# Delta recursion: one product per head pair in place of two per head

## The chip, the cores and the metric

One core of one Trainium2 chip runs the whole program. The metric is the device time of one launch in microseconds; the median of three runs is compared.

## The reference

One inference step of a two-layer decoder, for a prompt of 512 tokens and for 8 sequences that get 4 new tokens each. Each layer projects the normed rows once, and the columns go to three token mixers (spatial gating, windowed attention with 6 heads, gated delta recursion with 6 heads of 64); then an output projection, a residual, and a mixture of 32 experts. All of it is float32. The change touches the delta recursion of the prompt, which goes in chunks of 64 tokens, one state of 64x64 per head:

```
def step(s, inp):                      # s: (head, key dim, value dim)
    uu, ww, aa, qd, kd, gt = inp       # of one chunk of 64 tokens
    u_p = uu - einsum('bhcd,bhde->bhce', ww, s)
    o = einsum('bhcd,bhde->bhce', qd, s) + einsum('bhij,bhje->bhie', aa, u_p)
    s = gt[..., None, None] * s + einsum('bhcd,bhce->bhde', kd, u_p)
    return s, o
```

`uu` and `ww` come from a triangular solve inside the chunk, `qd` are the queries times their decay, `kd` the keys times theirs, `aa` is the masked query-key product.

## The kernel before

The prompt's 512 rows are four tiles of 128 tokens (t = 0 to 3), and each tile holds two chunks of 64 (c = 0 and 64); a fifth tile holds the 32 rows of the sampled sequences and has code of its own. Both layers run the same code, written out, so the recursion step occurs 4 x 2 x 2 = 16 times.

Every engine has its own instruction stream, and the streams meet in semaphores. The results of TensorE (PE) go into eight banks of PSUM. `schedule()` (line 172) writes down the order of all products of a layer as two lists of jobs: those that ScalarE (ACT) fetches from PSUM and those that VectorE (DVE) fetches. Each list rotates over four banks. Before PE writes job n it waits until job n - 4 of the list has been fetched (`job`), and it waits for a fetched result with `after`. VectorE waits for a filled bank with `get` and reports a fetched one with `kept`. `then` makes VectorE wait for its own last result.

`delta_tile` (line 1107) is PE's side of one tile, `delta_vec` (line 1769) VectorE's. For a tile they work out the decays, the transposes, the triangular inverse (a chain of products with evacuations between, L1119), then `u`, `w` transposed (`wT`, two jobs that ScalarE copies to `ET_`, L1012) and the decayed queries transposed (`qdT`, which VectorE copies to the first half of `KQ_`, L1810). `KQ_` holds earlier in the tile the transposed scaled keys and queries, 3 head pairs x 2 x 128 columns. Between these steps `side` puts pieces of the windowed attention of the prompt (points 0 to 14), on PE, ScalarE and VectorE alike.

Then come the two recursion steps. The transposed operands stand with two heads above each other in the 128 partitions; in `state` (128 x 384) head h has its 64 columns at 64h and only its own half of the partitions, the other half is zero. PE's order in one step:

- L1218, job `wS`: w times state, for each head a matmul of 128x64 weights and 64 columns, into partitions c to c + 63 of its bank.
- L1224, first half of job `o`: decayed queries times state, six more matmuls of that shape.
- a wait for VectorE's `u - wS` (L1842), which is written to `N_`.
- L1229, job `S`: decayed keys times `N_`, the addition to the state.
- L1233, second half of job `o`: the intra-chunk product, accumulated onto the bank of L1224.
- `side(12)` or `side(14)`, then a wait for the updated state.

VectorE, beside it: L1842 after `wS`; L1843, the state times its decay; L1847, two additions that update the state; L1850, the copy of `o` from PSUM to `O_`; the side work. In the trace each float32 matmul is two pairs of LDWEIGHTS and MATMUL, so six matmuls are x12.

Behind the four tiles stand the fifth tile, the attention of the sampled sequences against their cache, the output projection, the routing and the experts, whose weights SyncE streams in.

Of the kernel before, what the change touches and what calls it, by code (L numbers as in the profile page):

```python
# [171 lines left out]
def schedule():  # L172

    a, v = [], []
    a.append(("tapsT",))
    for t in range(NT):
        v += [("norm1", t, 0), ("norm1", t, 1)]
    for i in range(NCT + 2):
        if i < NCT:
            a += ([("convR", i // 3)] if i % 3 == 0 else []) + [("convP", i), ("convS", i)]  # L180
        if i >= 2:
            v += [("qkvP", i - 2), ("qkvS", i - 2)]
    v += [("tail", i) for i in range(3)]
    for piece in "ABC":
        for t in range(NT):
            a += [(piece, t, 0), (piece, t, 1)]
    v += [("wsT",), ("rep",), ("ws4",)]
    v += [("gate", t) for t in range(NT)]
    for t in range(NT):
        def side(point, t=t):  # L190
            for n in beside(t, point):
                jobs = side_jobs(n)
                a.extend(jobs[0])
                v.extend(jobs[1])
        a += [("cg", t), ("D", t), ("DT", t)]
        v += [("qT", t), ("kT", t), ("bT", t)]
        if t < NP:
            side(0)
        v += [("AA", t), ("AT0", t), ("AT1", t)]
        if t < NP:  # L200
            side(1)
        a += [("N2", t)]
        v += [("N2T", t)]
        if t < NP:
            side(2)
            a += [("N4", t)]
            v += [("N4T", t)]
        v += [("M1", t)]
        if t < NP:
            side(3)  # L210
            a += [("N8", t)]
            v += [("M2", t)]
            side(4)
            v += [("M3", t)]
            side(5)
            for m, b in enumerate((32, 64)):
                a += [("T", t, b), ("Y", t, b)]
                side(6 + 2 * m)
                v += [("X", t, b)]
                side(7 + 2 * m)  # L220
        v += [("u", t)]
        a += [("wT", t, c) for c in range(2 if t < NP else 1)]
        v += [("qdT", t)]
        if t < NP:
            side(10)
            for c in range(2):
                v += [("wS", t, c), ("S", t, c), ("o", t, c)]
                side(12 + 2 * c)
        else:
            v += [("wS4",), ("wST",), ("o4",)] + [("S4", g) for g in range(3)]  # L230
    for G in range(2):
        for g in range(3):
            a += [("kd", G, b, g) for b in range(4)]
            a += [("kr", G, b, g) for b in range(4)]
        v += [("sd", G), ("sr", G), ("sn", G)]
        v += [("ov", 0)] if G else []
        v += [("pd", G), ("pr", G), ("pn", G)]
    v += [("oT", 0), ("ov", 1), ("oT", 1)]
    for t in range(NT):
        a += [("mixT", t, 0), ("mixT", t, 1)]  # L240
    for i, t in enumerate(OUT_ORDER):
        u = OUT_ORDER[i - 1]
        v += [("out", 0, t)]
        if i >= 1:
            v += [("norm2", u, 0), ("norm2", u, 1)]
        if i == NT - 1:
            v += [("rank", 0)]
        v += [("out", 1, t)]
        if i == NT - 1:
            v += [("list", 0)]  # L250
        if i >= 1:
            v += [("logit", u)]
    t = OUT_ORDER[-1]
    v += [("norm2", t, 0), ("norm2", t, 1), ("logit", t), ("rank", 1), ("list", 1)]
    return a, v


def build(nc, ins, outs, consts_at, h_rows, y_rows):
    c_dram = ins["consts"]
    ctx = ExitStack()  # L260
    with ctx:
# [192 lines left out]
        class Signals:  # L454

            def __init__(self, L):
                self.layer = L

                def signal(name):
                    return ctx.enter_context(nc.semaphore(f"{name}_{L}"))  # L460
# [18 lines left out]
                self.delta_in = signal("delta_in")  # L479
                self.delta_w = signal("delta_w")  # L480
                self.delta_state = signal("delta_state")
                self.expand_ready = signal("expand_ready")
                self.keys_used = signal("keys_used")
                self.sprob_asked = signal("sprob_asked")
# [41 lines left out]
        def hd(ap, n=CH):  # L526
            return ap.rearrange("p (h n) -> p h n", h=n)
# [319 lines left out]
        def _(act):  # L847
# [34 lines left out]
            for L in range(DEPTH):  # L882
# [94 lines left out]
                for t in range(NT):  # L977
# [18 lines left out]
                    if t < NP:  # L996
                        side(t, 2)
                        out(("N4", t), N4_)
                        side(t, 3)
                        out(("N8", t), N2_)  # L1000
                        side(t, 4)
                        if t:
                            root(o_ss)
                        side(t, 5)
                        for m, b in enumerate((32, 64)):
                            out(("T", t, b), T_)
                            out(("Y", t, b), Y_)
                            side(t, 6 + 2 * m)
                            side(t, 7 + 2 * m)
                        for c in range(2):  # L1010
                            bank = get(("wT", t, c))
                            act.activation(hd(ET_, 3)[:, :, 64 * c:64 * c + 64], hd(bank[:, 0:3 * 64], 3), ACT.Copy).then_inc(s.act_drained, 1)  # L1012
                        for point in (10, 12, 14):
                            side(t, point)
                    else:
                        bank = get(("wT", t, 0))
                        root(o_ss)
                        act.activation(ET_[:, 0:192].rearrange("p (g n) -> p g n", g=3)[:, :, 0:NS],
                                       bank[:, 0:3 * NS].rearrange("p (g n) -> p g n", g=3), ACT.Copy).then_inc(s.act_drained, 1)
# [87 lines left out]
        def delta_tile(pe, s, t, job, after, tr, side):  # L1107
# [103 lines left out]
            after(("wT", t, len(chunks) - 1))  # L1211
            if prompt:
                for ci, c in enumerate(chunks):
                    def state_of(h):
                        return state[:, 64 * h:64 * h + 64]
                    bank, done = job(("wS", t, ci))
                    for h in range(CH):
                        mm = pe.matmul(bank[c:c + 64, 64 * h:64 * h + 64],  # L1218
                                       ET_[:, 128 * (h // 2) + c:128 * (h // 2) + c + 64],
                                       state_of(h), start=True, stop=True)  # L1220
                    mm.then_inc(done, 1)
                    o_bank, o_done = job(("o", t, ci))
                    for h in range(CH):
                        pe.matmul(o_bank[c:c + 64, 64 * h:64 * h + 64], KQ_[:, 128 * (h // 2) + c:128 * (h // 2) + c + 64],  # L1224
                                  state_of(h), start=h == 0, stop=False)
                    after(("wS", t, ci))
                    bank, done = job(("S", t, ci))
                    for h in range(CH):
                        mm = pe.matmul(bank[64 * (h % 2):64 * (h % 2) + 64, 64 * h:64 * h + 64],  # L1229
                                       kd_[c:c + 64, 64 * h:64 * h + 64], N_[c:c + 64, 64 * h:64 * h + 64], start=True, stop=True)  # L1230
                    mm.then_inc(done, 1)
                    for h in range(CH):
                        mm = pe.matmul(o_bank[c:c + 64, 64 * h:64 * h + 64], aT_[c:c + 64, 64 * h:64 * h + 64],  # L1233
                                       N_[c:c + 64, 64 * h:64 * h + 64], start=False, stop=h == CH - 1)
                    mm.then_inc(o_done, 1)
                    side(12 + 2 * ci)
                    after(("S", t, ci))
                return
# [530 lines left out]
        def delta_vec(dve, s, t, then, get, kept, inv_root, side):  # L1769
# [64 lines left out]
                delta_norm(dve, s, t - 1, then, inv_root)  # L1834
            copy(("u", t), E_[0:r])
            if prompt:
                copy(("qdT", t), KQ_[:, 0:CW])
                side(10)
                for ci in range(2):
                    c = slice(64 * ci, 64 * ci + 64)  # L1840
                    bank = get(("wS", t, ci))
                    kept(dve.tensor_tensor(N_[c, :], E_[c, :], bank[c, 0:CW], ALU.subtract))  # L1842
                    then(dve.tensor_tensor(hd(Sg_), hd(state), inner(ex_cg[:, 12 + 6 * ci:18 + 6 * ci], 64), ALU.mult))  # L1843
                    bank = get(("S", t, ci))
                    for hh in range(2):
                        p = slice(64 * hh, 64 * hh + 64)
                        ins = dve.tensor_tensor(hd(state[p, :])[:, hh::2, :], hd(Sg_[p, :])[:, hh::2, :], hd(bank[p, 0:CW])[:, hh::2, :], ALU.add)  # L1847
                    kept(ins, ("S", t, ci))
                    bank = get(("o", t, ci))
                    kept(dve.tensor_copy(O_[c, :], bank[c, 0:CW]))  # L1850
                    side(12 + 2 * ci)
            else:
                bank = get(("qdT", t))
# [506 lines left out]
```

## Time and profile before

| | |
|---|---|
| median of 3 runs | 1858.31 us (1849.74 to 1858.53) |
| profiled execution, span | 1860.5 us, mean granted TensorE clock 0.896 |
| PE | 1548.5 us busy (83%), 12952 matmul passes |
| weight loads | 1018.5 us (55%) |
| VectorE | 625.8 us (34%) |
| ScalarE | 400.1 us (22%) |
| GpSimd | 147.8 us (8%) |
| DMA | 337.22 MB, mean 181 GB/s |

The profile is of one execution, and its own time is its span; the runs have no profile. PE, VectorE and the others are engines, and a busy PE is not PE at its peak. PEclk is the share of the TensorE clock that was granted: 1.0 is 2.4 GHz, 0.5 is 1.2 GHz, and a mean between them tells how long each of the two levels lasted. A line such as L1224 is line 1224 of the kernel before.

### The profile page before, as it was taken

The page shows a single profiled execution, that of the slowest core. Times are in us where ns is not written, and L with a number is a line of the kernel's source. Part 1 is how long each engine was busy: PE and PEld are TensorE (multiplying, and loading weights), DVE is VectorE, ACT ScalarE, POOL GpSimd, SP SyncE. Part 2 cuts the span into 40 slices and gives each one's busy share as a digit, 9 for nine tenths or more (in the row PEclk, how much of TensorE's full clock was granted, in tenths as well). Part 3 has the DMA queues.
Part 4 walks back from the last instruction along what each step waited for, and adds up shares of the span by engine and source line. Part 5 has one row for each costly group of instructions (what it writes and reads, how often), then busy time and mean ns, then how long its engine had stood idle before and what let it go on. Part 6 is the DMA issues. An engine that isn't in the chain of part 4 may idle for free. (4 is left out here: it accounts for less than half of the span.)

```text
span 1860.5 us, 31290 instructions
## 1 busy us (share of the span) xinstructions
PE 1548.5 (83%) x12952; PEld 1018.5 (55%) x12952; DVE 625.8 (34%) x1625; ACT 400.1 (22%) x967; POOL 147.8 (8%) x185
## 2 busy tenths in 40 slices
PE   6999978887979798788389999788879797988782
PEld 3475656776545554445244765666765454554451
DVE  2442245665322311111244431556653133110114
ACT  4212032231511111111222211233215111111112
POOL 0000000000000122221000000000000001222210
PEclk9999898897889799999789999888868897999996
DMA  7140120002691599999700410200026826999994
GB/s 287 47 147 2 59 97 2 1 2 80 199 351 68 212 381 392 396 399 400 270 31 17 148 61 6 91 1 2 2 80 225 324 94 226 387 387 398 400 396 185
DMA packets 107115, 337.22 MB, mean 181 GB/s; under 512 B 33660, under 2 KB 57468, under 8 KB 82284
## 3 DMA queue, kind: packets, MB, share of 16 engines
q1 hardware_dynamic: 87708, 305.80, 44.0%
q0 software_dynamic: 12464, 25.92, 4.0%
q10 hardware_dynamic: 6816, 3.67, 0.7%
q8 instruction: 97, 1.59, 0.3%
q14 instruction: 30, 0.25, 0.0%
HBM read 313.25 MB, written 37.80 MB: 189 GB/s over the span
## 5 line engine op out<-in xcount | busy, mean ns | idle before, releaser
L1659 PE MATMUL bank<-ring,proj_raw 128*64 128x256 f32 x1536 | 198.9, 413 | 47.2 <-DMA ring<-in_w 45.5
L1403 PE MATMUL bank<-ring,hT_raw 128*128 128x384 f32 (+2 forms) x768 | 229.3, 462 | 0.0
L1403 PEld LDWEIGHTS bank<-ring,hT_raw 128*128 128x128 f32 x768 | 149.0, 195 | 78.0 <-issue 4.8
L1659 PEld LDWEIGHTS bank<-ring,proj_raw 128*64 128x64 f32 x1536 | 125.2, 143 | 106.2 <-issue 60.0
L2302 DVE TENSOR_TENSOR qkv_raw<-qkv_raw,bank 128x128 f32<-128x128 f32 x64 | 18.4, 287 | 431.1 <-ACT qkv_raw L1073 431.1
L1340 PE MATMUL bank<-hT_raw,ring 128*128 128x512 f32 x288 | 128.7, 600 | 0.0
L1564 PE MATMUL bank<-ring,hT_raw 128*128 128x512 f32 x256 | 113.6, 596 | 0.0
L825 POOL DMA_INDIRECT proj_raw<-h_rows,idx x64 | 60.9, 952 | 656.5 <-DVE idx L1952 385.2
L1119 PE MATMUL bank<-work 64*64 64x64 f32 (+1 forms) x1608 | 71.8, 253 | 37.6 <-DVE work L1804 26.2
L1679 PE MATMUL bank<-ring,proj_raw 128*64 128x512 f32 x384 | 92.9, 604 | 1.3 <-issue 1.3
L1119 PEld LDWEIGHTS bank<-work 64*64 64x64 f32 (+1 forms) x1608 | 65.4, 165 | 46.9 <-DVE work L1804 29.4
L1340 PEld LDWEIGHTS bank<-hT_raw,ring 128*128 128x128 f32 x288 | 53.8, 192 | 62.1 <-issue 61.1
L1293 PE MATMUL bank<-consts,proj_raw 128*128 128x128 f32 (+2 forms) x292 | 47.1, 296 | 47.6 <-DMA proj_raw<-in_c_conv_w 43.2
L1073 ACT ACTIVATE qkv_raw<-bank 128x128 f32<-128x128 f32 x64 | 17.7, 277 | 313.0 <-PE bank L1659 313.0
L1647 PEld LDWEIGHTS bank<-consts,proj_raw 64*128 64x128 f32 x512 | 61.3, 202 | 34.1 <-issue 34.1
L1659 PE MATMUL bank<-work,proj_raw 128*64 128x256 f32 x512 | 63.1, 398 | 19.5 <-DMA work<-in_w 18.3
L1647 PE MATMUL bank<-consts,proj_raw 64*128 64x64 f32 x512 | 70.1, 278 | 8.8 <-DMA proj_raw<-h_rows,idx 8.8
L1564 PEld LDWEIGHTS bank<-ring,hT_raw 128*128 128x128 f32 x256 | 47.4, 190 | 54.1 <-issue 54.0
L1293 PEld LDWEIGHTS bank<-consts,proj_raw 128*128 128x128 f32 (+2 forms) x292 | 38.5, 171 | 70.2 <-issue 48.8
L829 POOL DMA_INDIRECT y_rows<-proj_raw,idx x64 | 64.4, 1007 | 144.9 <-ACT proj_raw L1077 137.9
L1083 ACT ACTIVATE proj_raw<-bank 128x512 f32<-128x512 f32 x64 | 38.2, 597 | 165.8 <-PE bank L1679 165.8
L948 ACT ACTIVATE proj_raw<-bank 128x384 f32<-128x384 f32 (+2 forms) x48 | 21.5, 457 | 203.7 <-PE bank L1403 203.7
(323 smaller groups left out, 2157.8 us busy)
## 6 DMA issues: line engine op xcount, KB each, us to landing
ring<-in_w SPq DMA_DIRECT2D x144, 1024.0 KB, 23.6
work<-in_w SPq DMA_DIRECT2D x32, 1024.0 KB, 21.3
proj_raw<-in_w SPq DMA_DIRECT2D x16, 1024.0 KB, 29.8
ring<-in_w_in SPq DMA_DIRECT2D x10, 1536.0 KB, 16.8
ring<-in_cache_win_k SPq DMA_DIRECT2D x12, 768.0 KB, 5.8
ring<-in_cache_win_v SPq DMA_DIRECT2D x12, 768.0 KB, 6.5
ring<-in_w_out SPq DMA_DIRECT2D x4, 2048.0 KB, 16.7
proj_raw<-y_rows SPq DMA_DIRECT2D x16, 512.0 KB, 7.0
```

The lines of the kernel that those rows point to most:

```text
L825: pool.indirect_dma_start(rows_in[e % 3], None, h_rows[:, :], bass.IndirectOffsetOnAxis(list_x[0:CAP, e:e + 1], 0), bounds_check=2 * NTOK ...
L829: pool.indirect_dma_start(y_rows[:, :], bass.IndirectOffsetOnAxis(list_y[:, e:e + 1], 0), rows_out[e % 3], None, bounds_check=4 * NTOK - 1 ...
L948: act.activation(proj[0:ROWS[t], t, c:c + n], bank[0:ROWS[t], 0:n], ACT.Copy).then_inc(s.act_drained, 1)
L1083: act.activation(rows_out[k % 3], a_bank(A0 + 2 * k + 1)[:, :], ACT.Copy).then_inc(s.act_drained, 1)
L1119: mm = pe.matmul(bank[c:c + w, n * h:n * h + n], lhs(h, c), rhs(h, c), start=True, stop=True)
L1293: return pe.transpose(out, in_, ident[0:r, 0:r])
L1340: mm = pe.matmul(bank[:, 0:SEQ], w[:, k, :], hT[:, k, 0:SEQ], start=k == 0, stop=k == KT - 1)
L1403: mm = pe.matmul(bank[0:ROWS[t], 0:w.shape[2]], hT[:, k, 128 * t:128 * t + ROWS[t]], w[:, k, :], start=k == 0, stop=k == KT - 1)
L1564: mm = pe.matmul(bank[0:ROWS[t], :], hT[:, k, 128 * t:128 * t + ROWS[t]], w[:, k, :], start=k == 0, stop=k == KT - 1)
L1647: mm = pe.transpose(bank[:, CAP * c:CAP * c + CAP], rows_in[k % 3][:, c::KT], ident[0:CAP, 0:CAP])
L1659: mm = pe.matmul(bank[CAP * j:CAP * j + CAP, 0:256].rearrange("p (w f) -> p w f", w=2), rowsT[k % 2][:, CAP * c:CAP * c + CAP], w13[:, :, ...
L1679: mm = pe.matmul(bank[CAP * c:CAP * c + CAP, :], hidT[k % 2][:, CAP * j:CAP * j + CAP], w2[:, j, 512 * c:512 * c + 512], start=j == 0, sto ...
```

## The change

The job `wS` goes away. ScalarE writes the transposed w not to `ET_` but to `KQ_`, and VectorE writes the decayed queries beside it, so that each head pair has 256 columns: w of the first chunk, decayed queries of the first, decayed queries of the second, w of the second. For each chunk PE does one matmul per head pair, with 128 of these columns as weights and the 128 state columns of the pair, into all 128 partitions of the bank of `o`. For the first chunk w times state stands in partitions 0 to 63 and the queries' part in 64 to 127, for the second the other way round. VectorE subtracts from the half with w times state; the intra-chunk product is accumulated onto the other half, and L1850 copies from there. Two new semaphores, `state_read` (PE to VectorE) and `step_ready` (VectorE to PE), take the places of the job's. VectorE doesn't wait for its own copy of the decayed queries any more.

```diff
@@ schedule @@
-                v += [("wS", t, c), ("S", t, c), ("o", t, c)]
+                v += [("S", t, c), ("o", t, c)]
@@ scalar engine @@
-                            act.activation(hd(ET_, 3)[:, :, 64 * c:64 * c + 64], hd(bank[:, 0:3 * 64], 3), ACT.Copy).then_inc(s.act_drained, 1)
+                            act.activation(hd(KQ_, 3)[:, :, 192 * c:192 * c + 64], hd(bank[:, 0:3 * 64], 3), ACT.Copy).then_inc(s.act_drained, 1)
@@ delta_tile @@
-                    def state_of(h):
-                        return state[:, 64 * h:64 * h + 64]
-                    bank, done = job(("wS", t, ci))
-                    for h in range(CH):
-                        mm = pe.matmul(bank[c:c + 64, 64 * h:64 * h + 64],
-                                       ET_[:, 128 * (h // 2) + c:128 * (h // 2) + c + 64],
-                                       state_of(h), start=True, stop=True)
-                    mm.then_inc(done, 1)
                     o_bank, o_done = job(("o", t, ci))
-                    for h in range(CH):
-                        pe.matmul(o_bank[c:c + 64, 64 * h:64 * h + 64], KQ_[:, 128 * (h // 2) + c:128 * (h // 2) + c + 64],
-                                  state_of(h), start=h == 0, stop=False)
-                    after(("wS", t, ci))
+                    for gg in range(3):
+                        mm = pe.matmul(o_bank[:, 128 * gg:128 * gg + 128], KQ_[:, 256 * gg + 128 * ci:256 * gg + 128 * ci + 128],
+                                       state[:, 128 * gg:128 * gg + 128], start=gg == 0, stop=True, skip_group_check=True)
+                    mm.then_inc(s.state_read, 1)
+                    q = 64 - c
+                    pe.wait_ge(s.step_ready, 2 * t + ci + 1)
                     bank, done = job(("S", t, ci))
...
                     for h in range(CH):
-                        mm = pe.matmul(o_bank[c:c + 64, 64 * h:64 * h + 64], aT_[c:c + 64, 64 * h:64 * h + 64],
-                                       N_[c:c + 64, 64 * h:64 * h + 64], start=False, stop=h == CH - 1)
+                        mm = pe.matmul(o_bank[q:q + 64, 64 * h:64 * h + 64], aT_[c:c + 64, 64 * h:64 * h + 64],
+                                       N_[c:c + 64, 64 * h:64 * h + 64], start=False, stop=h == CH - 1, skip_group_check=True)
@@ delta_vec @@
-                copy(("qdT", t), KQ_[:, 0:CW])
+                bank = get(("qdT", t))
+                kept(dve.tensor_copy(hd(KQ_, 3)[:, :, 64:192], hd(bank[:, 0:CW], 3)))
                 side(10)
                 for ci in range(2):
-                    c = slice(64 * ci, 64 * ci + 64)
-                    bank = get(("wS", t, ci))
-                    kept(dve.tensor_tensor(N_[c, :], E_[c, :], bank[c, 0:CW], ALU.subtract))
+                    c, q = slice(64 * ci, 64 * ci + 64), slice(64 - 64 * ci, 128 - 64 * ci)
+                    dve.wait_ge(s.state_read, 2 * t + ci + 1)
+                    dve.tensor_tensor(N_[c, :], E_[c, :], v_bank(V_AT[("o", t, ci)])[c, 0:CW], ALU.subtract).then_inc(s.step_ready, 1)
...
-                    kept(dve.tensor_copy(O_[c, :], bank[c, 0:CW]))
+                    kept(dve.tensor_copy(O_[c, :], bank[q, 0:CW]))
```

## Rows read from the trace of the kernel before

**Rows 1.** Windows: busy us of PE, PEld, DVE, ACT, POOL; PEclk, DMA share, GB/s

```profile
600.00:905.00 305.00, 256.82 (x1699) 151.21 (x1698) 51.05 (x175) 40.25 (x107) 62.81 (x64) 0.94 0.92 355
1190.00:1366.00 176.00, 146.59 (x2121) 122.31 (x2118) 106.29 (x287) 49.54 (x123) 0.41 (x1) 0.84 0.03 6
270.00:443.00 173.00, 142.52 (x2160) 118.73 (x2156) 108.33 (x293) 51.62 (x130) 1.25 (x2) 0.89 0.03 7
```

**Rows 2.** Waits of SyncE's queue, 430 to 640 us: total, times, longest

```profile
SPq L724 <- PE bank L1512: 11.2, 1, 11.2
```

**Rows 3.** Chain that ended last, 1357 to 1366 us: start, us, what

```profile
1358.87 1.28 PE bank L1224 x12
...
1363.24 0.70 PE bank L1224 x12
```

**Rows 4.** Timeline of the last chunk: start, us, engine, line

```profile
1362.33 0.91 PE L1218 MATMUL bank<-state,ring 128*64 128x64 f32 x12
...
1363.07 0.86 PE L1224 MATMUL bank<-state,ring 128*64 128x64 f32 x12
1363.27 0.56 DVE L1842 TENSOR_TENSOR work<-ring,bank 64x384 f32<-64x384 f32 x1 [0.36 <-PE bank L1218]
...
1363.89 0.56 PE L1229 MATMUL bank<-work 64*64 64x64 f32 x12
```

**Rows 5.** Timeline of the first chunk of layer 1's second tile

```profile
336.45 0.55 DVE L1842 TENSOR_TENSOR work<-ring,bank 64x384 f32<-64x384 f32 x1
...
337.05 0.56 PE L1229 MATMUL bank<-work 64*64 64x64 f32 x12
```

**Rows 6.** Timeline of the first chunk of all

```profile
280.71 0.91 PE L1218 MATMUL bank<-state,ring 128*64 128x64 f32 x12 [2.52 <-DVE ring L1810]
...
281.73 0.55 DVE L1842 TENSOR_TENSOR work<-ring,bank 64x384 f32<-64x384 f32 x1 [1.07 <-PE bank L1218]
...
282.80 0.91 PE L1229 MATMUL bank<-work 64*64 64x64 f32 x12
```

**Rows 7.** Timeline of the last chunk but one

```profile
1357.32 1.54 PE L1218 MATMUL bank<-state,ring 128*64 128x64 f32 x12 [2.51 <-DVE ring L1810]
...
1358.97 0.55 DVE L1842 TENSOR_TENSOR work<-ring,bank 64x384 f32<-64x384 f32 x1 [1.71 <-PE bank L1218]
...
1360.08 0.59 PE L1229 MATMUL bank<-work 64*64 64x64 f32 x12
```

**Rows 8.** Timeline, 2.4 GHz: transposes and a side product

```profile
1349.97 0.55 PE L1293 MATMUL bank<-consts,hT_raw 128*128 128x128 f32 x3
...
1351.69 0.66 PE L1293 MATMUL bank<-consts,hT_raw 128*128 128x128 f32 x4
...
1352.18 0.78 PE L1434 MATMUL bank<-proj_raw,ring 128*128 128x64 f32 x6
```

**Rows 9.** Timeline, 1312 to 1330 us: transposes at 1.2 GHz, side product at 2.4

```profile
1317.67 1.49 PE L1293 MATMUL bank<-consts,qkv_raw 128*128 128x128 f32 x6
...
1323.99 0.48 PE L1444 MATMUL bank<-hT_raw 64*128 64x128 f32 x2
```

**Rows 10.** Lines by shape, DVE: busy us, mean ns, idle before

```profile
L1779 DVE COPY ring<-bank 128x384 f32<-128x384 f32 x8 | 4.5, 557 | 7.6 <-PE bank L1293 7.5
...
L1872 DVE COPY ring<-bank 32x384 f32<-32x384 f32 x2 | 1.1, 548 | 0.1
```

**Rows 11.** Timeline of layer 1's third tile, between its chunks

```profile
387.80 0.55 DVE L1850 COPY ring<-bank 64x384 f32<-64x384 f32 x1
...
389.49 0.91 PE L1218 MATMUL bank<-state,ring 128*64 128x64 f32 x12
```

**Rows 12.** Windows: first chunk of tile 0 to that of tile 1, both layers

```profile
280.60:335.40 54.80, 45.86 (x622) 37.05 (x622) 31.55 (x86) 15.84 (x39) 0.00 (x0) 0.81 0.01 2
1199.10:1256.90 57.80, 48.91 (x622) 39.34 (x622) 31.54 (x86) 15.84 (x39) 0.00 (x0) 0.76 0.01 1
```

**Rows 13.** Timeline of the first chunk of layer 1's fourth tile

```profile
432.96 0.91 PE L1218 MATMUL bank<-state,ring 128*64 128x64 f32 x12 [2.51 <-DVE ring L1810]
```

More of the change, by code:

```diff
@@ L481, in __init__ @@
                 self.delta_state = signal("delta_state")
+                self.state_read = signal("state_read")
+                self.step_ready = signal("step_ready")
                 self.expand_ready = signal("expand_ready")
```

## The prediction, made before the changed kernel was run

> **What bounds the kernel now.** I read the table of stages first. The prompt's part of the delta recursion lies in two stretches, 270 to 443 us and 1190 to 1366 us. DMA is 3% busy there, PE 142.52 of 173 us and 146.59 of 176 us, while the expert stretch behind it keeps the DMA engines at 0.92 of their time [rows 1]. A stretch like the recursion ends when its chain of dependent steps ends. What is saved there should reach the end, since the expert loads behind it are held by PE: the sync engine waits 11.2 us for the values product of the sample attention before it issues one of the first of them [rows 2]. That product comes after the recursion in PE's order. The page's chain reaches back only to 1348 us; that layer 1 behaves alike I take from the same order of work.
>
> Next I read the chain of waits inside the last recursion step, and then its timeline, because the two disagree. The chain books the products that the change takes out (L1224, decayed queries times state) at 0.70 us in one chunk and 1.28 us in another [rows 3]. The chain credits PE in its order of work, whoever waits. The timeline of the chunk at 1362.33 shows who does: L1218 (w times state) takes 0.91 us, VectorE's subtraction (L1842) starts at 1363.27 and ends at 1363.83, and the state product (L1229), which needs its result, starts at 1363.89 [rows 4]. In between PE runs L1224, 0.86 us from 1363.07, its last pass begun before 1363.83. So L1224 lies under the subtraction, and L1229 starts 0.06 us behind VectorE. The first chunk of this kind says the same: subtraction to 337.00, L1229 at 337.05 [rows 5]. Eleven of the sixteen chunks (4 tiles, 2 chunks, 2 layers) look like that, all at the 2.4 GHz level.
>
> In the other five PE is at 1.2 GHz when L1224 runs, and there L1224 outlasts the subtraction: first of them 281.73 + 0.55 = 282.28 against a start of L1229 at 282.80 [rows 6], last 1359.52 against 1360.08 [rows 7]. The five gaps are 0.52, 0.45, 0.56, 0.62 and 0.56 us.
>
> **The change part by part.**
> *Removed: six L1218 and six L1224 matmuls a chunk (12 passes each in the trace, two to a matmul). Added: three matmuls of 128x128 weights and 128 columns, six passes.* Two questions: when may VectorE begin its subtraction, and when may L1229 begin.
>
> The second first. After the change nothing stands on PE between the product and L1229 but the wait for the subtraction. In the eleven chunks this wait already decides: gain 0. In the five, each gap shrinks to the 0.06 us that the others show: 0.46 + 0.39 + 0.50 + 0.56 + 0.50 = 2.41 us. VectorE's own next work (the scaling of the state, 0.55 us beside the product) ends before L1229's end plus its pipeline, so it doesn't become late in their place. What VectorE waited for before its subtraction was L1218, not L1224 (the releaser in rows 4, 6 and 7): with L1224 gone the subtraction doesn't start earlier.
>
> The first question is the length of the new product, a shape that the trace doesn't have as a product. Nearest in form are the 128x128 transposes: four passes in 0.66 us at 2.4 GHz, with 0.11 us for each more (three take 0.55), so six are 0.88 us; six passes of a product with 128x128 weights and half as many columns take 0.78 us [rows 8]. At 1.2 GHz six transposes take 1.49 us [rows 9], against 1.54 us for the L1218 of a chunk at that level [rows 7]. I take 0.88, because weight and column count are those of the new product: 0.03 us shorter than L1218, eleven times, -0.33 us; for the other five 0. The bounds: 0.78 us is the floor (-0.13 a chunk). The ceiling is the pair of passes of L1444, 64x128 weights and 128 columns, which takes 0.48 us alone [rows 9]; if the three matmuls ran like three such pairs one behind the other they would take 1.44 us, +0.53 a chunk. Over 16 chunks: -2.1 to +8.5 us.
>
> The Trainium skill speaks for the upper end: "TensorE: Matmul & The Clock Gate", Part 3, says that a weight load overlaps a running matmul only if the two use different row groups, and every load here uses all rows. The transposes of rows 8, all rows too and 0.11 us apart, don't bear that out, L1444's pair does; what it would make of the time is the second rival below.
>
> *Moved, at no cost:* the evacuation of w (ScalarE) now goes to KQ_, that of the decayed queries (L1810) is written with a pitch of 256 columns; a copy of that shape with that pitch (L1779) takes 557 ns. The output copy (L1850) reads its 64 rows 64 partitions away from where it writes; a copy of as many columns, shifted by 32 rows, L1872, takes 548 ns [rows 10], and L1850 itself 0.55 us now [rows 11]. The copy of the decayed queries no longer makes VectorE wait for its own result; VectorE's next work behind it is the side attention or the wait for PE. I count nothing for that; with that cover gone it is a fraction of the 0.06 us hand-over, eight times.
>
> *Waits.* PE's wait for the subtraction and VectorE's wait for the product take the place of two waits at the same points, so what is queued behind them is the same: on PE the state product, the intra-chunk product and the side attention, on VectorE the state's scaling and update. Without the eight bank jobs a layer the four banks of VectorE's jobs rotate differently. Going through the job list, one wait becomes later: in each layer's third tile the second chunk's product needs the bank of the first chunk's output, four jobs back, so it waits for L1850. That copy ends at 388.35 and the product starts at 389.49 [rows 11], so there is 1.1 us of room; if side work went away and the room with it, the copy's 0.55 us would show, twice.
>
> **Sum.** -2.41 - 0.33 = -2.7 us against the profiled execution, whose span is 1860.5 us, 2.2 us above the median of the three runs, 1858.31. I take the difference from the median: **1855.6 us**. The likeliest case's own range is 1852 to 1860: from the floor of the product (-4.5) and from the case that the clock is high in the five chunks, plus part of a ceiling, with some us for the scatter of the runs.
>
> **Rivals.**
> *The chain is right and L1224 comes off in full:* 11 times 0.70 and 5 times about 1.3 us is 14 us, 1844 us. For it: rows 3. Against it: the 0.06 us in rows 4 and 5. 6%.
>
> *The wide product's loads don't hide:* -2.4 + 8.5 gives 1864 us, slower than before. For it L1444 in rows 9, against it the transposes in rows 8. It decides from 0.15 us a chunk. 8%.
>
> *PE idles where it now works, and its clock falls.* Between product and L1229 PE will stand for some 0.65 us in every chunk. In layer 1's first tile the clock dropped within the first chunk, after PE had stood idle for 2.52 us in front of it [rows 6]. What a drop costs is to be had from a pair of like stretches, first chunk of the first tile to first chunk of the second in either layer: 622 matmul passes in both, 54.80 us at a granted 0.81 and 57.80 us at 0.76 [rows 12]. That is 20.8 and 27.7 us at the lower level, so 3.0 us of time for 6.9 us of it, 0.43 us for each. If the other three tiles of each layer fell for 6.9 us more, it would be 6 times 3.0 us: 1858.3 - 2.7 + 18, **1873 us**. It passes 0.5% from about 28 us more at the lower level ((9.3 + 2.7) / 0.43). Against it: in the fourth tile of layer 1 PE stands idle 2.51 us before the first chunk and the product still takes 0.91 us [rows 13]. 10%. The Trainium skill ("TensorE: Matmul & The Clock Gate", "HAM oscillation") has the same danger: short bursts of matmuls with waits in between let the clock fall again and again. Rows 12 have the price of that, not its occurrence.
>
> *Nothing moves:* the five chunks are long by where the clock happened to be low in this one execution; elsewhere the gain is 0.3 us, 1858 us. 8%.
>
> *The lower group of runs:* one of the three runs before took 1849.74 us, the others 1858.31 and 1858.53. If the median after falls with the former, the same mechanism gives 1847 us. 12%.
>
> **How the numbers follow.** The forecast has 56%, with the cases above 100. A measurement of this kernel can tell 0.5%, 9.3 us, from no change, by that spread. Faster than 1849.0: the chain case (6) and most of the lower group (10), 16%. Slower than 1867.6: most of the clock case, 7%. Within: 77%. The range, 1846 to 1864 us, takes in the lower group and the ceiling of the product and leaves out the chain case, the clock case and some of the scatter.
>
> **What would show it.** In the changed kernel's timeline: the product's three matmuls as six passes in about 0.88 us at 2.4 GHz; the subtraction 0.55 us and starting at once behind; L1229 0.06 us behind the subtraction in all 16 chunks, at either clock. In chunks at 2.4 GHz the step from product to L1229 should stay at 1.56 us (1362.33 to 1363.89 now), in those at 1.2 GHz fall from 2.75 to about 2.2 us. The granted clock of the two recursion stretches should stay near 0.89 and 0.84. I am wrong if that step shortens by more than 0.2 us at 2.4 GHz (the chain was right), if the product takes over 1.05 us, or if the granted clock of these stretches falls by 0.05 and more.

## The result and the profile after

The changed kernel takes 1880.05 us (median of 4 runs, 1873.29 to 1888.96) against 1858.42 us before (1849.74 to 1863.1): a ratio of 1.0115, 95% interval 1.008 to 1.0151. Measured again on another occasion beside the kernel before it was 1882.79 against 1858.1 us, 1.0152 (1.0115 to 1.019). It is slower, by 22 to 25 us; 1855.6 us was forecast. The profiled execution has a span of 1871.5 us, 11.0 us over that of before, with a mean granted clock of 0.884 in place of 0.896.

First the step from product to state product, at 2.4 GHz, as [rows 4] had it. The timeline of a changed chunk of layer 2 (start, us, engine, line; L1218 is now the wide product, L1839 the subtraction, L1225 the state product):

```profile
1277.18 0.94 PE L1218 MATMUL bank<-state,ring 128*128 128x128 f32 x6
...
1278.16 0.55 DVE L1839 TENSOR_TENSOR work<-ring,bank 64x384 f32<-64x384 f32 x1
...
1278.76 0.57 PE L1225 MATMUL bank<-work 64*64 64x64 f32 x12 [0.64 <-DVE work L1839]
```

The step takes 1.58 us (1277.18 to 1278.76), against 1.56 in [rows 4]. PE now stands idle 0.64 us before L1225 (the bracket: how long the engine was idle, and what ended it). At 1.2 GHz, as [rows 7]:

```profile
344.20 1.65 PE L1218 MATMUL bank<-state,ring 128*128 128x128 f32 x6
...
345.88 0.56 DVE L1839 TENSOR_TENSOR work<-ring,bank 64x384 f32<-64x384 f32 x1 [0.95 <-PE bank L1218]
...
346.50 0.91 PE L1225 MATMUL bank<-work 64*64 64x64 f32 x12 [0.65 <-DVE work L1839]
```

Here the step is 2.30 us against 2.76 (1357.32 to 1360.08 in [rows 7]): 0.46 us of the 0.50 that were forecast for that chunk are there. Over all chunks of the changed kernel in which the clock stays at one level, the step is 1.54 to 1.61 us at 2.4 GHz and 2.24 to 2.30 us at 1.2 GHz. The moved copies cost nothing (lines by shape, mean ns before the second bar; L1834 writes the decayed queries with the wide pitch, L1847 copies the output across 64 partitions):

```profile
L1847 DVE COPY ring<-bank 64x384 f32<-64x384 f32 x16 | 8.9, 555 | 6.4 <-PE bank L1229 6.0 <-DVE state L1844 0.3
...
L1834 DVE COPY ring<-bank 128x384 f32<-128x384 f32 x8 | 4.5, 558 | 0.3
```

So at the same clock neither this step nor the moved copies got longer. The stretches did. Windows from the first to the last chunk of each layer (columns as in [rows 1], the last three PEclk, DMA share, GB/s), the kernel before:

```profile
280.70:436.80 156.10, 130.33 (x1930) 108.62 (x1931) 97.97 (x268) 46.95 (x115) 0.00 (x0) 0.88 0.03 7
1199.10:1362.30 163.20, 137.32 (x1930) 114.38 (x1930) 98.07 (x269) 46.95 (x115) 0.00 (x0) 0.83 0.03 7
```

the changed kernel, and below it the changed kernel in its second profile (from the second measurement):

```profile
282.00:454.10 172.10, 142.32 (x1804) 116.01 (x1805) 98.14 (x269) 47.03 (x115) 0.00 (x0) 0.77 0.03 6
1214.20:1374.30 160.10, 131.18 (x1804) 107.81 (x1805) 98.08 (x268) 47.08 (x115) 0.00 (x0) 0.84 0.03 7
```

```profile
282.80:447.50 164.70, 134.68 (x1804) 109.82 (x1805) 98.23 (x269) 46.95 (x115) 0.00 (x0) 0.82 0.03 6
1211.20:1375.50 164.30, 134.70 (x1804) 109.82 (x1805) 98.22 (x268) 46.94 (x115) 0.00 (x0) 0.82 0.03 6
```

PE has 126 passes fewer in each stretch and needs more time. PEclk is a mean of 0.5 and 1.0, so 2 x (1 - PEclk) x length was spent at 1.2 GHz: before 93 us of 319.3, after 79 + 51 = 130 us of 332.2, in the second profile 59 + 59 = 118 of 329.0. What such a microsecond costs can be read from the changed kernel alone, second tile to third in either layer, the same work:

```profile
340.30:396.50 56.20, 47.26 (x592) 38.99 (x592) 32.41 (x90) 15.76 (x39) 0.00 (x0) 0.76 0.01 2
1277.10:1324.00 46.90, 37.74 (x593) 31.07 (x592) 32.07 (x89) 15.76 (x39) 0.00 (x0) 0.96 0.01 2
```

27.0 against 3.8 us at the lower level and 9.3 us of time: 0.40 us for each, where [rows 12] gave 0.43. The 37 and 25 us more make 15 and 10 us; the two stretches together grew by 12.9 and 9.7 us. The two profiled executions are the shortest of their kernel's runs, so they show 11 and 16 of the 22 to 25 us; the others have no trace, but their mean clock goes with their span: 1873.6 us at 0.884, 1882.9 at 0.881, 1887.1 at 0.876.

### The profile page after: what moved, and what is told of

Same layout as the page of the kernel before. It is cut to its first block and busy times, and to the rows that moved or that the text cites. A ratio compares the mean times of both kernels' runs of the same rounds, so it can differ in the third digit from the quotient of the medians.

```text
span 1871.5 us, 30710 instructions
## 1 busy us (share of the span) xinstructions
PE 1554.8 (83%) x12664; PEld 1016.8 (54%) x12664; DVE 625.8 (33%) x1625; ACT 399.7 (21%) x967; POOL 148.0 (8%) x185
## 3 DMA queue, kind: packets, MB, share of 16 engines
q8 instruction: 95, 1.56, 0.3%
```

## Experiments

Three theories stood: A, PE's new idle time under the subtraction lets the clock fall; B, the wide product does; C, it is neither, but the moved copies, the waits or the rotation of the banks.

**Fill the gap, narrow.**

```diff
+                    bank, done = job(("S", t, ci))
+                    for h in range(CH):
+                        at = 256 * (h // 2) + 128 * ci + q
+                        pe.matmul(bank[0:64, 64 * h:64 * h + 64], KQ_[:, at:at + 64], state[:, 64 * h:64 * h + 64], start=True, stop=True)
                     pe.wait_ge(s.step_ready, 2 * t + ci + 1)
-                    bank, done = job(("S", t, ci))
```

> The changed kernel plus twelve passes of idle work on PE between the product and its wait for the subtraction: six matmuls of 128x64 weights and 64 columns, the shape of the removed L1224, into the bank of the state product, which overwrites them. Theory A (PE stands idle some 0.65 us in each recursion chunk, the clock falls in and behind the chunks): the clock comes back, 1852 to 1864 us, ratio to before 0.997 to 1.003, at most some 25 us at 1.2 GHz more than before in the two recursion stretches. Theory B (the wide product itself, six passes of 128 columns in place of twelve of 64, lets the clock fall, not the gap): stays at 1873 to 1889 us. Theory C (not the clock: the moved evacuations, the waits, the rotation of the banks): 1873 to 1889 us too, with the added work hidden at 2.4 GHz.

Measured: 1863.11 us, 1.002 (0.9998 to 1.0041). A holds, B and C fall: the wide product, the copies, the waits and the banks are all still there, and more work on PE takes the loss away (the 5 us left are not clear of the noise).

**Open the gap in the kernel before.**

```diff
-                    for h in range(CH):
-                        pe.matmul(o_bank[c:c + 64, 64 * h:64 * h + 64], KQ_[:, 128 * (h // 2) + c:128 * (h // 2) + c + 64],
-                                  state_of(h), start=h == 0, stop=False)
...
-                                       N_[c:c + 64, 64 * h:64 * h + 64], start=False, stop=h == CH - 1)
+                                       N_[c:c + 64, 64 * h:64 * h + 64], start=h == 0, stop=h == CH - 1)
```

> The kernel before with L1224 left out, so the part of the output that the old state gives through the decayed queries is missing; the product for w stays narrow, all waits and banks stay. PE then stands idle under the subtraction as in the changed kernel. Theory A: slower than before, 1868 to 1888 us, with more of the recursion at 1.2 GHz. Theories B and C: 1853 to 1859 us, the long chunks at 1.2 GHz shorter by 0.4 to 0.5 us.

Measured: 1884.65 us, 1.0151 (1.0116 to 1.0185). Taking L1224 out of the kernel before, and nothing else, costs as much as the change.

**The product in two halves.**

```diff
-                    for gg in range(3):
-                        mm = pe.matmul(o_bank[:, 128 * gg:128 * gg + 128], KQ_[:, 256 * gg + 128 * ci:256 * gg + 128 * ci + 128],
-                                       state[:, 128 * gg:128 * gg + 128], start=gg == 0, stop=True, skip_group_check=True)
-                    mm.then_inc(s.state_read, 1)
+                    for half in (c, q):
+                        for gg in range(3):
+                            at = 256 * gg + 128 * ci + half
+                            mm = pe.matmul(o_bank[half:half + 64, 128 * gg:128 * gg + 128], KQ_[:, at:at + 64],
+                                           state[:, 128 * gg:128 * gg + 128], start=gg == 0, stop=True, skip_group_check=True)
+                        if half == c:
+                            mm.then_inc(s.state_read, 1)
```

> The changed kernel with the product in two: three matmuls of 128x64 weights and 128 columns for w, which VectorE waits for, then three for the decayed queries, which lie under the subtraction. Layout, waits and banks are those of the changed kernel. Theory A: no gap, 1852 to 1864 us. Theory B: narrow weights again, 1852 to 1864 us. Theory C: 1873 to 1889 us.

Measured: 1871.08 us, 1.0083 (1.0051 to 1.0115), between all that was expected. The trace shows that the gap is not closed, which is the likely reason why A missed the number. The timeline of a chunk (L1221 both halves, L1228 the state product):

```profile
1271.00 1.12 PE L1221 MATMUL bank<-state,ring 128*64 128x128 f32 x12 [1.18 <-DVE ring L1837]
...
1271.88 0.55 DVE L1842 TENSOR_TENSOR work<-ring,bank 64x384 f32<-64x384 f32 x1
...
1272.48 0.56 PE L1228 MATMUL bank<-work 64*64 64x64 f32 x12 [0.36 <-DVE work L1842]
```

The twelve passes take 1.12 us, not twice the 0.94 us of the six wide ones. The subtraction, which waits for the first half alone, begins 0.88 us behind the product's start, not much earlier than behind the wide product (0.98 us), and 0.36 us of idle time is left.

**Fill the gap, wide.**

```diff
+                    bank, done = job(("S", t, ci))
+                    for gg in range(3):
+                        at = 256 * gg + 128 * ci
+                        pe.matmul(bank[:, 128 * gg:128 * gg + 128], KQ_[:, at:at + 128], state[:, 128 * gg:128 * gg + 128], start=True, stop=True)
                     pe.wait_ge(s.step_ready, 2 * t + ci + 1)
-                    bank, done = job(("S", t, ci))
```

> As the first, but the idle work under the subtraction is the wide product once more (three matmuls of 128x128 weights and 128 columns, six passes). Theory A: 1852 to 1864 us, as with the narrow filler. Theory B: 1873 to 1889 us, wide passes don't keep the clock. Theory C: 1873 to 1889 us.

Measured: 1856.63 us, 0.9996 (0.9966 to 1.0027). A again; wide passes hold the clock as well as narrow ones.

The clock of the stretches bears it out. Windows as above, of the kernel before without L1224, the product in halves, the narrow and the wide filler:

```profile
281.00:450.10 169.10, 139.34 (x1856) 113.87 (x1854) 98.74 (x270) 46.98 (x115) 0.00 (x0) 0.79 0.03 6
1217.00:1385.30 168.30, 138.18 (x1857) 112.82 (x1855) 98.78 (x270) 46.96 (x115) 0.00 (x0) 0.80 0.03 6
...
281.50:447.30 165.80, 139.15 (x1856) 114.17 (x1855) 98.65 (x270) 47.04 (x115) 0.00 (x0) 0.81 0.03 6
1213.00:1378.70 165.70, 138.46 (x1858) 113.89 (x1857) 98.69 (x271) 46.98 (x115) 0.00 (x0) 0.81 0.03 6
...
281.50:448.60 167.10, 141.28 (x1894) 116.52 (x1893) 98.54 (x270) 46.96 (x115) 0.00 (x0) 0.83 0.03 6
1214.00:1373.50 159.50, 134.25 (x1893) 111.42 (x1893) 98.53 (x270) 46.98 (x115) 0.00 (x0) 0.86 0.03 7
...
282.00:436.00 154.00, 127.94 (x1854) 105.55 (x1855) 98.42 (x271) 46.98 (x115) 0.00 (x0) 0.91 0.03 7
1205.00:1364.10 159.10, 134.53 (x1849) 112.42 (x1849) 98.52 (x271) 47.09 (x115) 0.00 (x0) 0.85 0.03 7
```

That is 138, 126, 101 and 75 us at 1.2 GHz, and 337.4, 331.5, 326.6 and 313.1 us for both stretches, against 93 and 319.3 before.

The five kernels stand in one order in the view of lines by shape. The idle time of PE before the state product, in all 16 chunks, is the number behind the second bar: the changed kernel, then before without L1224, the product in halves, the narrow and the wide filler.

```profile
L1225 PE MATMUL bank<-work 64*64 64x64 f32 x192 | 12.5, 285 | 10.3 <-DVE work L1839 10.3
```

```profile
L1226 PE MATMUL bank<-work 64*64 64x64 f32 x192 | 12.8, 288 | 11.3 <-DVE work L1839 11.3
```

```profile
L1228 PE MATMUL bank<-work 64*64 64x64 f32 x192 | 11.8, 273 | 4.3 <-DVE work L1842 4.1
```

```profile
L1228 PE MATMUL bank<-work 64*64 64x64 f32 x192 | 11.1, 261 | 0.0
```

```profile
L1228 PE MATMUL bank<-work 64*64 64x64 f32 x192 | 10.1, 244 | 0.0
```

10.3, 11.3, 4.3, 0 and 0 us of idle time go with 1.0115 to 1.0152, 1.0151, 1.0083, 1.002 and 0.9996. The loss is two to three times the idle time, though the idle time itself is no delay: it lies under VectorE's subtraction. The next experiments show that this order holds only while PE's other waits stay as they are.

**Fill other idle places too.** If A is right, PE's old idle time costs as well.

`last_a[0]` is the last job of ScalarE's list that PE has begun, so the idle work goes into the bank of the next one, which overwrites it.

```diff
+            def idle_work(count):
+                n = last_a[0] + 1
+                pe.wait_ge(s.act_drained, n - 3)
+                for i in range(count):
+                    pe.matmul(a_bank(n)[:, 0:128], ident, const("upto"), start=True, stop=True)
...
             side(0)
+            idle_work(5)
             after(("bT", t))
...
             side(1)
+            idle_work(8)
             pe.wait_ge(s.delta_w, 2 * t + 2)
...
             side(10)
+            idle_work((8, 4, 1, 8, 4)[t])
             after(("qdT", t))
```

> The fourth experiment (changed kernel, wide idle work under the subtraction) plus idle work in three other places of each tile where PE waits for VectorE: 5 matmuls of 128x128 weights and 128 columns before the wait for the transposed keys, 8 before the wait for the masked matrix (2 to 4 us idle there), 8, 4, 1, 8, 4 (by tile) before the wait for the decayed queries (up to 2.5 us). Theory A (idle stretches of PE let the clock fall, and 1 us at 1.2 GHz costs 0.4 us): the two recursion stretches, 91 us at 1.2 GHz in the kernel before, keep less than 35, so 20 to 30 us faster than before, 1828 to 1840 us. Rival A2 (only the gap under the subtraction matters): as the fourth, 1850 to 1862 us. Rival D (the idle work is in the way of what follows): over 1862 us.

> The kernel before with the idle work of the last experiment at the three places, and no other change. Theory A: 1830 to 1842 us; the change itself is then worth some 0 to 3 us either way (the last against this one). Rival A2: 1853 to 1862 us. Rival D: over 1862 us.

> The changed kernel with the idle work at the three places but none under the subtraction. Theory A: idle stretches add up wherever they are, so part of the loss comes back, 1836 to 1862 us. Rival A2: the gap decides alone, 1868 to 1889 us.

> The changed kernel again, on the same chip as these. Theory A and all others: 1868 to 1889 us, ratio 1.008 to 1.015. If its first measurement was an accident of that chip: 1850 to 1862 us.

Measured: 1839.21 us (0.9909, 0.9882 to 0.9937) for the changed kernel with the gap filled, 1839.71 us (0.991, 0.9884 to 0.9936) for the kernel before, 1848.77 us (0.9954, 0.9928 to 0.998) for the changed kernel with its gap left open, and 1882.79 us for the repeat. All four times lie in A's ranges (the first gains 18.9 us, a little less than the 20 to 30 named beside its range); A2 and D fall. The windows of the two recursion stretches, the first of these kernels and then the second:

```profile
282.00:429.80 147.80, 132.45 (x1954) 110.70 (x1953) 98.58 (x270) 46.98 (x115) 0.00 (x0) 0.97 0.03 7
1193.40:1343.60 150.20, 135.33 (x1952) 112.77 (x1952) 98.57 (x270) 46.98 (x115) 0.00 (x0) 0.94 0.03 7
```

```profile
281.00:431.50 150.50, 135.69 (x2040) 113.39 (x2039) 98.75 (x270) 46.98 (x115) 0.00 (x0) 0.94 0.03 7
1199.20:1345.40 146.20, 131.24 (x2037) 110.07 (x2036) 98.86 (x271) 46.98 (x115) 0.00 (x0) 0.98 0.03 7
```

At 0.94 to 0.98 the stretches take 298.0 and 296.7 us against 319.3 before. Both kernels beat the one before by 0.9%, and between them there is no difference: with the clock held high the change is worth nothing either way, as the eleven chunks of the prediction said.

The third of these kernels corrects the picture. It leaves the gap open, and in its profiled execution (1845.11 us, the second shortest of eleven) PE stands idle before the state product as long as in the changed kernel, and yet the clock stays high:

```profile
284.00:432.40 148.40, 128.71 (x1913) 106.08 (x1911) 98.73 (x271) 46.92 (x115) 0.00 (x0) 0.97 0.03 7
1199.00:1346.80 147.80, 128.49 (x1911) 105.87 (x1909) 98.67 (x270) 46.92 (x115) 0.00 (x0) 0.97 0.03 7
...
L1228 PE MATMUL bank<-work 64*64 64x64 f32 x192 | 9.0, 226 | 10.4 <-DVE work L1852 10.4
```

The stretches take 296.2 us, no more than with the gap filled. So in this execution the gap alone did not let the clock fall; in the changed kernel it does so on top of PE's other waits. The median is still 9.6 us above the first kernel's, and the runs spread from 1838.87 to 1872.79 us; that the clock falls in the long ones is likely by their means (0.92 in the shortest, 0.898 in the longest), but of the eleven only the profiled one has a trace.

## Why the prediction was wrong

- *L1224 lies under the subtraction at 2.4 GHz, gain 0.* Right: 1.58 us now, 1.56 before.
- *0.39 to 0.56 us a chunk at 1.2 GHz.* Right in the one shown: 2.30 against 2.76 us, 0.46 of 0.50.
- *The product's length.* 0.94 us against 0.88 taken, at 1.2 GHz 1.65 against an L1218 of 1.54: +0.03 us and +0.11 us a chunk instead of -0.03 and 0, 1 to 2 us in all, inside the bounds. The rival of loads that don't hide (1.44 us) is ruled out. The rule of the Trainium skill that stood beside it ("TensorE: Matmul & The Clock Gate", Part 3: a weight load overlaps a running matmul only on other row groups) doesn't agree with these 0.94 us for six passes on all rows, near the 0.88 us of six transposes.
- *Moved copies, waits, banks at no cost.* Right, 555 and 558 ns; the fillers brought the time back with all of them in place.
- *The step that failed:* "nothing stands on PE between the product and L1229 but the wait for the subtraction", costed at 0 in eleven chunks. The wait itself is free. What it replaces was not: L1224, under the subtraction and of no account on the chain, kept PE at work, and without it the stretches spend 37 and 25 us more at 1.2 GHz and the kernel loses 22 to 25 us. The prediction's own sign of this, a granted clock lower by 0.05 and more, shows in the first stretch: 0.77 and 0.82 against 0.88.
- *The rival that came true, at 10%.* Its price was right (0.43 us for each us at the lower level, 0.40 measured), its 41 us and 1873 us near. That the size fits is in part luck, for where the clock falls differs from execution to execution. The rival left the first tile of each layer out; there the changed kernel shows, and below it in its second profile:

```profile
282.00:340.30 58.30, 48.41 (x586) 38.37 (x586) 31.73 (x87) 15.88 (x39) 0.00 (x0) 0.74 0.00 1
1214.20:1277.10 62.90, 54.02 (x586) 43.75 (x586) 32.07 (x87) 15.93 (x39) 0.00 (x0) 0.65 0.01 1
...
282.80:336.20 53.40, 43.18 (x586) 34.23 (x587) 31.76 (x88) 15.83 (x39) 0.00 (x0) 0.84 0.01 1
1211.20:1264.60 53.40, 43.21 (x587) 34.28 (x587) 31.78 (x87) 15.83 (x39) 0.00 (x0) 0.84 0.01 2
```

Against [rows 12], 26 of the 37 us more lie in these tiles in the first profile and none of the 25 in the second.

- *The evidence against that rival* was one of two like cases: layer 1's fourth tile starts its product at 2.4 GHz behind 2.51 us of idle time [rows 13], but layer 2's starts it at 1.2 GHz behind the same 2.51 us, in the same trace [rows 7]. And in the changed kernel layer 1's fourth tile starts at 1.2 GHz too:

```profile
447.94 1.65 PE L1218 MATMUL bank<-state,ring 128*128 128x128 f32 x6 [2.86 <-DVE ring L1834]
```

- The rule that the prediction cited for this rival (the Trainium skill, "TensorE: Matmul & The Clock Gate", "HAM oscillation": short bursts of matmuls with waits between them let the clock fall again and again) has the direction that the runs show. Its example waits for DMA; the gap that made the difference here is 0.64 us a chunk, on top of the waits that the kernel had before.
- *That the chain would be right* (L1224 in full, 14 us) fell with the 1.58 us.

What stays open: why the chip lets the clock fall where it does. The runs show which kernels lose it, not what it counts. The runs of the changed kernel without a profile are longer than the profiled one by up to 17 us, and that this is the clock too is read from their means alone. Nor is it shown where the 9.6 us arise by which the kernel with the open gap and the other places filled is longer than the one with all of them filled.

## What to carry to other kernels

In a latency-bound stretch, matmuls that are hidden under another engine may still pay for themselves by keeping PE at work: before they are taken out, read the granted clock of the stretch and price it from two like stretches at different levels. Where a stretch shows a low mean clock (here 0.88 and 0.83), a few throwaway matmuls into a bank that the next job overwrites, placed where PE waits anyway, are a cheap trial; here they gave 0.9%. And a change that empties PE should be timed with a filler in the hole, so that its own effect is seen apart from the clock's.

## What was not expected of the hardware

Idle time of 0.64 us a chunk, 10.3 us in all and hidden under the subtraction, went with 22 to 25 us more. The same 10.4 us went with no longer stretches in the profiled execution in which PE's other waits were filled. Twelve passes with 64 weight columns and 128 moving ones took 1.12 us, hardly more than six with 128 weight columns (0.94 us), though the program has the halves one behind the other.
